# A chunk's triangular inverse by way of its two 64x64 diagonal blocks

### Which function is being tuned?

```
g = -exp(a_log) * softplus(da + dt_bias);  beta = sigmoid(db)
o, s = gated_delta(q, k, v, beta, g, s0)      # per head, chunked WY form
# in a chunk: N = -beta * (k k^T) * decay, strictly lower triangular, 128 x 128
# T = (I - N)^-1 = I + N + N^2 + ... + N^127
# w = T (beta * decay * k),  u = T (beta * v); the state then passes from chunk to chunk
```

### What was edited?

The powers and the growing inverse are kept for the two 64x64 diagonal blocks of each chunk only, side by side on the partitions (`PW`, `PT`, `Th`, 64 columns for each chunk and not 128). Each product of two 128x128 matrices becomes two 64x64 products, one on partitions 0 to 63 and columns 0 to 63 of the array, one on the other half of both (`diagonal`). Five levels are enough for a block of 64, and the transposed power is wanted for levels 1 to 4. The off-diagonal corner of `Tt` is then made from three groups of small operations: a transpose of one finished block and a product of the corner of N with the other (`corner_right`), and the product of these two (`corner`), with a copy by ScalarE and one by VectorE between them and one by VectorE behind. `Tt` is set to zero once at the start. N has a buffer of its own, `Nl`.

```diff
-        PW = cut(2, NP, P)
-        PT = cut(2, NP, P)
+        Nl = cut(NP, P)
+        PW = cut(2, NP, HB)
+        PT = cut(2, NP, HB)
+        Th = cut(NP, HB)
         Tt = cut(NP, P)
...
-        LV = 6
+        LV = 5
+        halves = (slice(0, HB), slice(HB, P))
...
                 act.wait_ge(s_Nt_ps, h + 1)
-                act.activation(PT[:, 0, :, :], PB[3][:, :].rearrange("p (n k) -> p n k", n=NP), ACT.Copy).then_inc(s_Nt_done, 1)
+                for r in halves:
+                    act.activation(PT[r, 0, :, :], PB[3][r, :].rearrange("p (n k) -> p n k", n=NP)[:, :, r], ACT.Copy).then_inc(s_Nt_done, 1)
 
                 def power(k):
-                    act.wait_ge(s_lev_p, h * LV + k)
-                    act.activation(PW[:, k % 2, :, :], PB[0][:, :].rearrange("p (n k) -> p n k", n=NP), ACT.Copy).then_inc(s_ev_p, 1)
+                    act.wait_ge(s_lev_p, h * (LV + 1) + k)
+                    act.activation(PW[:, k % 2, :, :], PB[0][:, 0:NP * HB].rearrange("p (n k) -> p n k", n=NP), ACT.Copy).then_inc(s_ev_p, 1)
...
-                power(6)
                 ptc(3)
                 act.wait_ge(s_smp_ps, h * 11 + 7)
                 act.activation(wqT[:, :, 0, :], PB[6][:, 480:512].rearrange("p (b l) -> p b l", b=B), ACT.Copy, scale=-1.0).then_inc(s_sW_done, 1)
                 act.activation(wqT[:, :, 1, :], qk[:, 0, TP:T].rearrange("p (b l) -> p b l", b=B), ACT.Copy).then_inc(s_sW_done, 1)
+                act.wait_ge(s_lev_pt, h * LV + LV)
+                act.activation(PT[0:HB, 1, :, :], PB[1][0:HB, 0:NP * HB].rearrange("p (n k) -> p n k", n=NP), ACT.Copy).then_inc(s_ev_p, 1)
...
-                    last = tr(PB[3][:, n * P:(n + 1) * P], PW[:, 0, n, :], ident[:, :])
+                    last = tr(PB[3][:, n * P:(n + 1) * P], Nl[:, n, :], ident[:, :])
                 last.then_inc(s_Nt_ps, 1)
                 qs_, ks_ = qk[:, 0, TP:T], qk[:, 1, TP:T]
                 b6 = PB[6]
 
+                def diagonal(bank, lhs, rhs):
+
+                    for n in range(NP):
+                        for r in halves:
+                            last = mm(PB[bank][r, n * HB:(n + 1) * HB], lhs(n, r), rhs(n, r), start=True, stop=True)
+                    return last
+
+                def power_of(k):
+                    if k == 0:
+                        return lambda n, r: Nl[r, n, r]
+                    return lambda n, r: PW[r, k % 2, n, :]
+
+                def turned_power(k):
+                    return lambda n, r: PT[r, k % 2, n, :]
+
                 def square(k):
                     if k == 1:
-                        pe.wait_ge(s_Nt_done, h + 1)
+                        pe.wait_ge(s_Nt_done, h * 2 + 2)
                         pe.wait_ge(s_attn_done, h + 1)
                     else:
-                        pe.wait_ge(s_ev_p, h * LV + (k - 1))
-                        pe.wait_ge(s_ev_pt, h * (LV - 1) + (k - 1))
-                    a = (k - 1) % 2
-                    each(0, PT[:, a, :, :], PW[:, a, :, :]).then_inc(s_lev_p, 1)
+                        pe.wait_ge(s_ev_p, h * (LV + 1) + (k - 1))
+                        pe.wait_ge(s_ev_pt, h * LV + (k - 1))
+                    pe.sem_inc(s_passed, 1)
+                    diagonal(0, turned_power(k - 1), power_of(k - 1)).then_inc(s_lev_p, 1)
                     if k < LV:
-                        each(1, PW[:, a, :, :], PT[:, a, :, :]).then_inc(s_lev_pt, 1)
+                        diagonal(1, power_of(k - 1), turned_power(k - 1)).then_inc(s_lev_pt, 1)
 
                 def grow(k):
 
-                    pe.wait_ge(s_ev_p, h * LV + k)
+                    pe.wait_ge(s_ev_p, h * (LV + 1) + k)
                     if k == 1:
                         pe.wait_ge(s_Tt0_done, h + 1)
                         pe.wait_ge(s_kvr_done, h * 3 + 3)
                     else:
-                        pe.wait_ge(s_ev_t, h * LV + (k - 1))
-                    each(2, PW[:, k % 2, :, :], Tt).then_inc(s_lev_t, 1)
+                        pe.wait_ge(s_ev_t, h * (LV + 2) + (k - 1))
+                    pe.sem_inc(s_passed, 1)
+                    diagonal(2, power_of(k), lambda n, r: Th[r, n, :]).then_inc(s_lev_t, 1)
+
+                lo_, hi_ = halves
+
+                def corner_right():
+
+                    pe.wait_ge(s_ev_t, h * (LV + 2) + LV + 1)
+                    pe.sem_inc(s_passed, 1)
+                    for n in range(NP):
+                        last = tr(PB[1][lo_, n * HB:(n + 1) * HB], Tt[lo_, n, lo_], ident[lo_, lo_])
+                    last.then_inc(s_lev_pt, 1)
+                    for n in range(NP):
+                        last = mm(PB[0][lo_, n * HB:(n + 1) * HB], Nl[hi_, n, lo_], Tt[hi_, n, hi_], start=True, stop=True)
+                    last.then_inc(s_lev_p, 1)
+
+                def corner():
+
+                    pe.wait_ge(s_ev_p, h * (LV + 1) + LV + 1)
+                    pe.wait_ge(s_ev_pt, h * LV + LV)
+                    pe.sem_inc(s_passed, 1)
+                    for n in range(NP):
+                        last = mm(PB[2][lo_, n * HB:(n + 1) * HB], PT[lo_, 1, n, :], PT[lo_, 0, n, :], start=True, stop=True)
+                    last.then_inc(s_lev_t, 1)
 
...
-                square(6)
                 grow(5)
                 pv(3)
                 pe.wait_ge(s_sW_done, h * 3 + 2)
@@ -1321,13 +1369,14 @@
                 for b in range(B):
                     last = mm(b6[:, b * 2 * L:(b + 1) * 2 * L], Sb[:, b, :], wqT[:, b, :, :].rearrange("p a l -> p (a l)"), start=True, stop=True)
                 last.then_inc(s_smp_ps, 1)
-                grow(6)
+                corner_right()
                 pe.wait_ge(s_smp_done, h * 13 + 13)
                 pe.sem_inc(s_passed, 1)
                 mm(b6[0:TS, 64:192], sS[:, 5, 96:128], sS[:, 0, :], start=True, stop=False)
                 mm(b6[0:TS, 64:192], wqo[:, 0, :], ident[:, :], start=False, stop=True)
                 mm(b6[0:TS, 192:320], wqo[:, 1, :], ident[:, :], start=True, stop=True).then_inc(s_smp_ps, 1)
-                pe.wait_ge(s_ev_t, h * LV + LV)
+                corner()
+                pe.wait_ge(s_ev_t, h * (LV + 2) + LV + 2)
                 pe.wait_ge(s_pt_done, h * NP + NP)
                 each(3, Rk, Tt).then_inc(s_wT_ps, 1)
...
-                    last = stt(PW[:, 0, n, :], PB[0][:, n * P:(n + 1) * P], hsc[:, 1, n:n + 1], Es[:, n, :], ALU.mult, ALU.mult)
+                    last = stt(Nl[:, n, :], PB[0][:, n * P:(n + 1) * P], hsc[:, 1, n:n + 1], Es[:, n, :], ALU.mult, ALU.mult)
...
-                dve.wait_ge(s_Nt_done, h + 1)
-                tt(Tt, PT[:, 0, :, :], ident[:, :].unsqueeze(1).to_broadcast([P, NP, P]), ALU.add).then_inc(s_Tt0_done, 1)
+                dve.wait_ge(s_Nt_done, h * 2 + 2)
+                tt(Th, PT[:, 0, :, :], identh[:, :].unsqueeze(1).to_broadcast([P, NP, HB]), ALU.add).then_inc(s_Tt0_done, 1)
+                h4 = lambda b, r: PB[b][r, 0:NP * HB].rearrange("p (n k) -> p n k", n=NP)
+                lo_, hi_ = halves
+
                 def powt(k):
-                    dve.wait_ge(s_lev_pt, h * (LV - 1) + k)
-                    cp(PT[:, k % 2, :, :], v4(1)).then_inc(s_ev_pt, 1)
+                    dve.wait_ge(s_lev_pt, h * LV + k)
+                    cp(PT[:, k % 2, :, :], h4(1, slice(0, P))).then_inc(s_ev_pt, 1)
 
                 def growt(k):
-                    dve.wait_ge(s_lev_t, h * LV + k)
-                    tt(Tt, v4(2), Tt, ALU.add).then_inc(s_ev_t, 1)
+                    dve.wait_ge(s_lev_t, h * (LV + 1) + k)
+                    if k < LV:
+                        tt(Th, h4(2, slice(0, P)), Th, ALU.add).then_inc(s_ev_t, 1)
+                    else:
+                        for r in halves:
+                            tt(Tt[r, :, r], h4(2, r), Th[r, :, :], ALU.add).then_inc(s_ev_t, 1)
 
...
-                powt(5)
                 growt(4)
                 denom(3)
                 growt(5)
                 dve.wait_ge(s_smp_ps, h * 11 + 8)
                 cp(wqo[:, :, :].rearrange("p a (b l) -> p a b l", b=B), b6[:, 0:64].rearrange("p (b a l) -> p a b l", b=B, a=2)).then_inc(s_smp_done, 1)
-                growt(6)
+                dve.wait_ge(s_lev_p, h * (LV + 1) + LV + 1)
+                cp(PT[lo_, 0, :, :], h4(0, lo_)).then_inc(s_ev_pt, 1)
+                dve.wait_ge(s_lev_t, h * (LV + 1) + LV + 1)
+                cp(Tt[lo_, :, hi_], h4(2, lo_)).then_inc(s_ev_t, 1)
 
                 dve.wait_ge(s_gate_done, 1 + h * NT + NT)
                 dve.wait_ge(s_pv_ps, h * NP + NP)
```

### What did one profiled run look like?

The page is one execution under the profiler, slowest core; times in us unless marked ns, Lnnn a source line. Parts: engine busy times, 40 slices in busy tenths (PEclk is TensorE's granted clock), DMA queues, the critical chain, the costliest instruction groups (busy, mean ns, idle before and its releaser), DMA issues.

```text
span 1591.2 us, 20952 instructions
## 1 busy us (share of the span) xinstructions
PE 1370.8 (86%) x6824; PEld 784.8 (49%) x6824; DVE 827.7 (52%) x1742; ACT 333.2 (21%) x901; POOL 245.4 (15%) x356
## 2 busy tenths in 40 slices
PE   5899989999999999999998699669688877877881
PEld 4548557576584674755756565423233322322320
DVE  1296685874867858758588413553223222222325
ACT  3123223232221232312223211101111110111112
POOL 2210121111201211112102100013111111111100
PEclk9999999999999999999999879789899998989996
DMA  8921030310211302103011341359999999999984
GB/s 194 163 54 42 29 94 2 80 41 28 56 38 35 87 15 67 41 28 80 14 37 33 152 153 40 148 229 412 418 411 399 416 401 418 392 378 419 407 348 183
DMA packets 126884, 277.85 MB, mean 175 GB/s; under 512 B 21500, under 2 KB 95158, under 8 KB 102134
## 3 DMA queue, kind: packets, MB, share of 16 engines
q1 hardware_dynamic: 103990, 196.21, 34.1%
q10 hardware_dynamic: 10704, 66.06, 11.4%
q0 software_dynamic: 12160, 15.19, 3.0%
HBM read 272.43 MB, written 30.62 MB: 190 GB/s over the span
## 4 chain that ended last, share of the span: by engine, by line
PE 49%; DMA 20%; DVE 19%; issue 8%; ACT 4%; ACTq 0%; DVEq 0%; SPq 0%; POOLq 0%; POOL 0%
DMA arena<-in_w_up 18%; PE PB L1522 10%; PE PB L1161 7%; DVE arena L1696 5%; PE PB L1155 5%; DVE arena L1668 4%; PE PB L1111 4%; PE PB L1427 3%; PE PB L1239 2%; PE PB L1267 2%; PE PB L1542 1%; PE PB L1132 1%; PE PB L1361 1%; PE PB L1088 1%; PE PB L1322 1%
## 5 line engine op out<-in xcount | busy, mean ns | idle before, releaser
L1522 PE MATMUL PB<-arena 128*64 128x512 f32 x1024 | 264.0, 663 | 77.6 <-DMA arena<-in_w_up 69.1
L1522 PEld LDWEIGHTS PB<-arena 128*64 128x64 f32 x1024 | 76.4, 151 | 237.4 <-issue 147.7
L2045 DVE TENSOR_SCALAR arena<-arena 128x256 f32<-128x256 f32 x32 | 9.5, 296 | 325.7 <-ACT arena L996 325.6
L1155 PE MATMUL PB<-arena 128*128 128x384 f32 x512 | 171.2, 488 | 6.5 <-DVE arena L1669 6.5
L1161 PE MATMUL PB<-arena 128*128 128x128 f32 x1280 | 165.2, 284 | 6.2 <-ACT arena L874 5.5
L1137 PE MATMUL PB<-arena 128*128 128x512 f32 x384 | 169.1, 596 | 0.0
L1161 PEld LDWEIGHTS PB<-arena 128*128 128x128 f32 x1280 | 154.8, 197 | 14.0 <-ACT arena L874 7.4
L935 ACT ACTIVATE arena<-PB 128x512 f32<-128x512 f32 (+3 forms) x116 | 60.0, 521 | 407.8 <-PE PB L1530 208.8
L1542 PE MATMUL PB<-arena 128*64 128x512 f32 x512 | 119.9, 611 | 13.9 <-issue 10.2
L1155 PEld LDWEIGHTS PB<-arena 128*128 128x128 f32 x512 | 95.4, 190 | 70.8 <-DVE arena L1669 7.6
L1137 PEld LDWEIGHTS PB<-arena 128*128 128x128 f32 x384 | 71.6, 190 | 88.0 <-issue 87.5
(11 more groups left out here) (436 smaller groups left out, 1990.3 us busy)
## 6 DMA issues: line engine op xcount, KB each, us to landing
arena<-in_w_gate SPq DMA_DIRECT2D x64, 1024.0 KB, 11.2
arena<-in_w_down SPq DMA_DIRECT2D x64, 1024.0 KB, 17.6
arena<-in_w_up ACTq DMA_DIRECT2D x60, 1024.0 KB, 14.7
arena<-in_w_in SPq DMA_DIRECT2D x58, 512.0 KB, 6.3
Sb<-in_state_dn SPq DMA_DIRECT2D x8, 512.0 KB, 4.0
out<-Sb POOLq DMA_DIRECT2D x8, 512.0 KB, 3.9
arena<-in_w_out SPq DMA_DIRECT2D x1, 4096.0 KB, 12.4
arena<-in_w_up SPq DMA_DIRECT2D x4, 1024.0 KB, 8.1
```

The costliest lines, as they stand in the source:

```text
L1155: last = mm(gate_bank[(n + 1) % 2][0:R, 0:3 * P], hT[:, c, n * P:n * P + R], wrow[:, c, :, :].rearrange("p g k -> p (g k)"), start=c == 0, ...
L1522: last = mm(gu_bank[a][half[k], :], xT[:, a, c, half[k]], wgu[a][:, k, :, c, :], start=c == 0, stop=c == KC - 1)
```

### What were the times without the change?

| | us |
|---|---|
| time, median of 3 runs | 1599.27 (1593.62 to 1603.06) |
| span of the profiled execution | 1591.2 |
| PE busy | 1370.8 (86%) |
| PEld busy | 784.8 (49%) |
| DVE busy | 827.7 (52%) |
| ACT busy | 333.2 (21%) |

### What was expected?

The prediction took TensorE to set the pace where the change acts. Saving 4.4 us a head, less 0.8 and 0.6 us of waits, nets 3.0 us, 24 us over eight heads: 1575 us, range 1553 to 1599.

### What happened to the run time?

New time over old: 1.0145, so slower.

The changed kernel took 1619.7 us (median, 1612.2 to 1626.0) beside 1600.5 us for the kernel before; the ratio is 1.0145, 95% interval 1.011 to 1.018. It is slower, above the forecast range of 1553 to 1599. The profiled execution has a span of 1620.2 us (1591.2 before), TensorE's mean granted clock fell from 0.933 to 0.893 of full speed, and the matmul records went from 6824 to 7688.

The account below looks back on a forecast made before the run.

Parts of the forecast that it names:

- The sum for the levels: TensorE in each head's levels: 16.8 us before, 11.2 us plus 1.2 for the corner after.
- 0.05 us for a small instruction: Half-size products in the levels: estimated between column-tile matmuls at about 0.04 us and weight loads at 0.11 us.
- a saving of 4.4 us of TensorE time in a head: Levels and corner of each head: TensorE time saved by smaller products, before waits are given back.
- the 0.124 taken: Large products of the levels before the change: about 0.124 us apiece, 0.99 us a group of 8.
- The tile pairs do overlap: Half-size products on two tiles: claimed to overlap, from column tiles where 64 matmuls go at about 0.04 us each.
- the rival of 1644 us on tiles that don't: Tile pairs in the levels don't overlap, 0.09 us an instruction: some 45 us slower, about 1644 us; slower had chance 0.11.
- 0.8 for the corner's chain: End of the levels: corner_right, copy, corner, copy follow with little between; 0.8 us more idle a head.
- 0.6 for the levels: Levels closer together wait more for evictions and softmax on VectorE: another 0.6 us a head given back.
- The share that the forecast used: Middle of the levels: VectorE busy 18.4 of 25 us, TensorE 23.2, so TensorE was taken to set the pace.
- 3.0 were forecast: Each head: net gain of 3.0 us after waits, 24 us over eight heads.

### Why was the prediction wrong?

**The main cause.** The change made TensorE idle in small pieces inside the levels of each head, the granted clock fell to 1.2 GHz behind them, and the head's dense work ran at half speed meanwhile. The number that shows it: the changed kernel with unread 64x64 products put into three idle places of each head took 1587.6 us, not 1619.7. Nothing was taken away in it, and with 128x128 products it is the same, 1588.0. The mean granted clock was 0.933 before, 0.893 in the changed kernel and 0.928 with these products in. Within the filled kernel, heads of the same instructions took 100.9 us at the full clock and 104.8 to 104.9 with 10 us at the half clock. The Trainium skill, "TensorE: Matmul & The Clock Gate", Part 1, says that the slower clock is the default and that activity releases it; these runs agree, with the addition that an idle piece of 1.2 us, the last of a few in a mostly busy stretch, was followed by its loss in all eight heads of one run, and that it was also lost behind small products with no idle piece (below).

**The sum for the levels: right in sign, mis-sized twice.** The forecast took 0.05 us for a small instruction, from loads and matmuls on column tiles in another part of the head, and so a saving of 4.4 us of TensorE time in a head. The trace has 48 of them in 1.61 us at the full clock; less the 0.22 us of the last one's own pipeline that is 0.030 us each. The large ones, by the same count, are 0.112 us (24 in 2.84, less 0.27), less than the 0.124 taken. So 14 groups of 16 are 6.6 us and the corner's three groups 1.4 us, where 17 groups of 8 were 15.2: the saving is 7.2 us. The tile pairs do overlap, as the forecast had it, and the rival of 1644 us on tiles that don't was wrong in its mechanism. The Trainium skill, "TensorEngine Tiling (Array Packing)", Key Properties, says that different tiles can load weights and multiply in parallel; eight 64x64 instructions on one tile alone take 0.68 us, 0.066 each by the same count, and in pairs on two tiles 0.030 each, which agrees.

**What comes back as waits: mis-sized most.** The forecast gave back 1.4 us a head, 0.8 for the corner's chain and 0.6 for the levels. The chain shows a single wait of 0.51 us behind the last corner product; the levels give back the rest. At the full clock, in the filled kernel, the stretch from the transposes of N to the product with `Rk` is 30.7 us beside 32.6 before: 1.9 us shorter, so 5.3 of the 7.2 us came back. Most of it can be named. The wait for ScalarE's copy of the turned N grew from 0.69 to 0.96 us. The wait for VectorE's last gate grew from 1.5 to 2.1 us in the changed kernel, because the next step starts 4.89 us behind the transposes whatever the squaring takes; waits of 1.07 and 1.05 us for small copies behind a softmax, and one of 1.2 for `pT` (0.3 before), are new. The share that the forecast used, VectorE busy 18.4 of 25 us, looked like room, but VectorE's softmax and gates set when each step may go on. Most of what the smaller products saved became idle time of TensorE. The two errors offset each other in part: the net is 1.9 us a head, where 3.0 were forecast. The Trainium skill, "TensorEngine Tiling (Array Packing)", PSUM Bottleneck, warns that faster tiles leave the emptying of PSUM as it was; here it is rather VectorE's other work, and the order in which it comes to its copies.

**The step that failed: idle time taken at its own length.** The forecast priced new waits as microseconds and no more, though the kernel before shows what hangs on them. Its rows had a granted clock of 0.86 in the window that holds the last level (675 to 700 us), and the forecast gave the clock no term. The account in averages of a head, from the traces: at the full clock the change is worth 102.8 - 100.9 = 1.9 us. The heads before averaged 103.9, so 1.1 us were lost to the clock; after, 107.1, so 6.2 us. Then 5.1 us more lost less 1.9 won is the 3.2 us that each head grew. The 100.9 is one head of the filled kernel, so the split is good to some tenths.

**Where the clock falls matters, not only how long.** With only the first of the three idle places filled, the levels kept their clock, but every head then lost it at the next long idle piece, 1.24 us ahead of the third attention product (`pv`), and had it back only some 20 us later; the kernel took 1636.3 us. With that place and the one behind the corner filled as well, no head lost it there. In the changed kernel, heads with 14 to 17 us at the half clock, 3 to 7 of them early in the levels, take 105 to 106 us; heads with some 20 us, all from late in the levels on, take 109. In the filled kernel 10 us at the half clock behind the levels cost 3.9 us, so 7 us early in the levels cost about 0.9 us, an estimate from these heads: there a half clock is mostly hidden, since TensorE waits for VectorE anyway.

**What stays open.** Idle time is not the whole cause. In seven of the eight heads of the kernel with all three idle places filled, the clock still fell behind the levels, mostly for 3.4 us and in two heads for 10, and there TensorE had had no idle piece above 0.3 us for some 15 us; it had just done the samples' products of 8 columns and small products on tiles of 64 and 32 rows. The kernel before has those samples' products too, and such a fall in three heads. With the corner left out (its numbers are then wrong) the kernel took 1577.8 us and spent 3 to 7 us at the half clock behind the levels, though the idle piece of 1.2 us ahead of the `pv` was still there. So the idle pieces have a part in the fall behind the levels (with them filled it was shorter), and the corner has one; that the samples' small products have one is likely from the traces and not shown by a run. No run gives each its share. Nor is it shown why the 2.13 us piece was followed by a fall early in the levels in five heads of the changed kernel and not in the other three, or what the half-size products alone do: the kernel with full-size levels and the corner took 1618.4 us, but with two more copies on VectorE. Another order of VectorE's work wasn't tried.

### What carries over to other kernels?

Where TensorE is the bound by a small margin, taking work out of it makes idle time, and the clock may fall for the next 10 to 20 us: look at the granted clock of each stretch, and price a new wait by the dense work behind it. Before making a product smaller, ask which engine ends the wait behind it; if it is another, shorten that one first or move the waiting copy up. Unread products in idle pieces are a quick test of the clock. Fill all the long pieces: filling one of three cost more (1636 us) than filling none (1620). And compare heads or iterations of one run that differ in their granted clock alone, which prices the clock with no further run.

### What did the runs show of the hardware?

- Idle pieces of TensorE of 1.2 and 2.1 us in a mostly busy stretch were followed by a fall from 2.4 to 1.2 GHz; it lasted 3 to 7 us in the levels and some 20 us in the worst place. Not every such piece was: the 2.1 us one was in five of eight heads of the changed kernel. Pieces of 1.1 us in the filled kernel passed without one, and those of 1.5 us in the kernel before in six of eight heads.
- The clock also fell with no idle piece above 0.3 us in the some 15 us before, behind products of 8 columns and on tiles of 64 and 32 rows (seven of eight heads of the filled kernel).
- TensorE was over 90% busy for 20 us at the half clock (the kernel with one place filled, 371 to 391 us).
- As fillings of idle pieces, pairs of 64x64 float32 products did as much as 128x128 ones (1587.6 and 1588.0 us).
- On pairs of diagonal 64x64 tiles a float32 instruction with 64 columns was issued every 0.030 us, on one such tile alone every 0.066 us, on the whole array with 128 columns every 0.112 us.
